# Layer norm LN1 computed by the up-projection's column blocks, with pieces laid between convolutions, and the sample's projections in the receptance's PSUM bank

## What was changed

LN1 is cut into blocks of 352, 352 and 320 columns and the 34-column block, and VectorE takes all tiles. The sums of the last output tile are made in halves. The third block and the sample's columns are normalised between the convolutions of the first up-projection chunks; each chunk waits only for the blocks that it reads. The first eight tiles of the up-projection go chunk by chunk. In the second group, the narrow products take the sample's 32 columns along, and the sample's products of key and value are made after the receptance's, in its bank; their weight tiles are held until then, and the loads into their slots are asked for at the receptance's round.

```diff
-HEAD = 6
+HEAD = 8
...
-        head = [(ft, 0) for ft in range(HEAD)] + [(ft, ci) for ft in range(HEAD) for ci in (1, 2)]
+        head = [(ft, ci) for ci in range(3) for ft in range(HEAD)]
...
+    LB = [(0, 352), (352, 352), (704, 320), (1024, TX)]
+    LORDER = (0, 3, 1, 2)
+
+    def sums_of(b):
+
+        return {0: (0,), 1: (0, 1), 2: (1,), 3: (2,)}[b]
...
-            c0, n = (OUTW - 1, GT - OUTW + 1) if narrow else (0, GT)
+            c0, n = (OUTW - 1, GT - OUTW + 1 + TS) if narrow else (0, GT)
...
-                r_.then_inc(*s.inc("pe_done", key, ("used", q)))
-                if gi == 1:
-                    pb, free = PS.take(("sp",) + key)
+                done = [("used", q)] if gi != 1 or nm not in ("k", "v") else []
+                if gi == 1 and nm == "r":
+
+                    for i, other in enumerate("kv"):
+                        q_ = RW_AT[(gi, other, u)]
+                        for kc in range(16):
+                            r_ = mm(pb[:, n + i * TS:n + (i + 1) * TS], wsl[q_ % NWB][:, kc, :], hT[:, kc, GT:GT + TS], kc == 0, kc == 15)
+                        done.append(("used", q_))
+                r_.then_inc(*s.inc("pe_done", key, *done))
+                if gi == 1 and nm == "lor0":
+                    pb, free = IP.take(("sp",) + key)
...
-        for bi in (0, 2, 1):
-            c0, n = BL[bi]
-            pm, free1 = ring.take(("m1", bi))
-            p2, free2 = ring.take(("m2", bi))
-            for w in s.need("pe", ("zs1", bi), ("zs2", bi), *free1, *free2): pe.wait_ge(*w)
-            mm(pm[:, 0:n], onesM[:], zs1[:, c0:c0 + n], True, True).then_inc(*s.inc("pe_done", ("m1", bi)))
-            mm(p2[:, 0:n], onesM[:], zs2[:, c0:c0 + n], True, True).then_inc(*s.inc("pe_done", ("m2", bi)))
+        for b in LORDER:
+            c0, n = LB[b]
+            pm, free1 = ring.take(("m1", b))
+            p2, free2 = ring.take(("m2", b))
+            for w in s.need("pe", *[("zs1", i) for i in sums_of(b)], *[("zs2", i) for i in sums_of(b)], *free1, *free2): pe.wait_ge(*w)
...
-                for w in s.need("pe", ("ld", "up", ft), ("h1x",), ("h1", 15, 0), *([("h1", 15, 1)] if ci else []), *free): pe.wait_ge(*w)
+                for w in s.need("pe", ("ld", "up", ft), *([("h1x",), ("h1", 15, 0)], [("h1", 15, 0), ("h1", 15, 1)], [("h1", 15, 1), ("h1", 15, 2), ("h1s",)])[ci], *free): pe.wait_ge(*w)
...
+            narrow = is_narrow(gi, nm)
             for w in s.need("act", key, *x_before("x", gi, nm, u)): act.wait_ge(*w)
-            act.activation(t1[:, 0:n], IP.at(key)[:, 0:n], AF.Identity, scale=m_).then_inc(*s.inc("act_done", ("t1",) + key))
+            pb = IP.at(key)
+            n = GT - OUTW + TS if narrow else GT - 1
+            r_ = act.activation(t1[:, 0:n], pb[:, 0:n], AF.Identity, scale=m_)
+            if narrow and nm == "r":
+                for i, other in enumerate("kv"):
+                    o_ = V_MU + tile_of(other, u)
+                    r_ = act.activation(t1[:, 128 + i * TS:128 + (i + 1) * TS], pb[:, n + 1 + i * TS:n + 1 + (i + 1) * TS], AF.Identity, scale=vec[:, o_:o_ + 1])
+            r_.then_inc(*s.inc("act_done", ("t1",) + key))
...
+        def mean1(b):
+            c0, n = LB[b]
+            for w in s.need("act", ("m1", b), ("zs2", 14, "main"), ("zs2", 0), ("zs2", 1)): act.wait_ge(*w)
+            act.activation(zsq[0][:, c0:c0 + n], ring.at(("m1", b))[:, 0:n], AF.Square).then_inc(*s.inc("act_done", ("zm2", b)))
+            act.copy(zmu[:, c0:c0 + n], ring.at(("m1", b))[:, 0:n]).then_inc(*s.inc("act_done", ("zmu", b), ("rd", ("m1", b))))
+
+        def inverse1(b):
+            c0, n = LB[b]
+            for w in s.need("act", ("zvar", b)): act.wait_ge(*w)
+            act.activation(zrs[:, c0:c0 + n], zrs[:, c0:c0 + n], AF.Ln, bias=LN_EPS, scale=1.0).then_inc(*s.inc("act_done", ("zln", b)))
+            for w in s.need("act", ("zln", b)): act.wait_ge(*w)
+            act.activation(zrs[:, c0:c0 + n], zrs[:, c0:c0 + n], AF.Exp, scale=-0.5).then_inc(*s.inc("act_done", ("zrs", b)))
+
+        def affine1(f, b):
+            c0, n = LB[b]
+            for w in s.need("act", ("zn1", f, b)): act.wait_ge(*w)
+            act.activation(h1T[:, f, 2 + c0:2 + c0 + n], Zt[f][:, c0:c0 + n], AF.Identity, bias=vec[:, V_L1B + f:V_L1B + f + 1],
+                           scale=vec[:, V_L1G + f:V_L1G + f + 1]).then_inc(*s.inc("act_done", ("h1", f, b)))
+
+        mean1(0)
+        inverse1(0)
+        for b in LORDER[1:]:
+            mean1(b)
+        for f in range(16):
+            affine1(f, 0)
+            if f in (1, 4, 7):
+                inverse1({1: 3, 4: 1, 7: 2}[f])
+        for f in range(16):
+            affine1(f, 1)
...
+        for i, (j, cis) in enumerate(pair_order(0)):
+            if 2 <= i < 6:
+                for f in range(4 * (i - 2), 4 * (i - 1)):
+                    affine1(f, 2)
+            gated(j, cis)
...
+                r_ = sample(pb[:, n + 1:n + 1 + TS], t1[:, n + 1:n + 1 + TS], t_, dst_s)
+                if nm == "r":
+                    for i, other in enumerate("kv"):
+                        r_ = sample(pb[:, n + 1 + (i + 1) * TS:n + 1 + (i + 2) * TS], t1[:, 128 + i * TS:128 + (i + 1) * TS], tile_of(other, u), xs_[other][:, u * TS:(u + 1) * TS])
...
+                if f == 15 and bi < 2:
+                    for w in s.need("dve", ("zr", f, bi), ("zs1", f - 1, "main")): dve.wait_ge(*w)
+                    dve.tensor_tensor(zs1[:, c0:c0 + n], zs1[:, c0:c0 + n], Zt[f][:, c0:c0 + n], ALU.add).then_inc(*s.inc("dve_done", ("zs1", bi)))
...
-        mine = [f for f in range(16) if f % 4 != 3]
+        def pieces(b, f0, f1):
+            for f in range(f0, f1 + 1):
+                if f < f1:
+                    centred(f, b)
+                if f > f0:
+                    scaled(f - 1, b)
+
+        def few(nm, t0, t1):
+
+            n, z = t1 - t0, Zx[:, :, t0:t1]
+            mu_, rs_ = (x[:, 1024 + t0:1024 + t1].unsqueeze(1).to_broadcast([128, 16, n]) for x in (zmu, zrs))
+            for w in s.need("dve", ("zmu", 3), ("zrs", 3), ("zqx",)): dve.wait_ge(*w)
+            dve.tensor_tensor(z, z, mu_, ALU.subtract).then_inc(*s.inc("dve_done", ("zx1", nm)))
+            for w in s.need("dve", ("zx1", nm)): dve.wait_ge(*w)
+            dve.tensor_tensor(z, z, rs_, ALU.mult).then_inc(*s.inc("dve_done", ("zx2", nm)))
+            for w in s.need("dve", ("zx2", nm)): dve.wait_ge(*w)
+            dve.tensor_tensor(z, z, b3(vec[:, V_L1G:V_L1G + 16], n), ALU.mult).then_inc(*s.inc("dve_done", ("zx3", nm)))
+            for w in s.need("dve", ("zx3", nm)): dve.wait_ge(*w)
+            dve.tensor_tensor(z, z, b3(vec[:, V_L1B:V_L1B + 16], n), ALU.add).then_inc(*s.inc("dve_done", ("zx4", nm)))
+            for w in s.need("dve", ("zx4", nm)): dve.wait_ge(*w)
+
         variance(0)
+        for f in range(17):
+            if f < 16:
+                centred(f, 0)
+            if f:
+                scaled(f - 1, 0)
+            if f == 1:
+                variance(3)
+            if f == 4:
+                variance(1)
+            if f == 6:
+                few("first", TS, TX)
+                dve.tensor_scalar(h1T[:, :, 0:2], Zx[:, :, TS:TX], flag[:, 0:1], None, ALU.mult).then_inc(*s.inc("dve_done", ("h1x",)))
+            if f == 7:
                 variance(2)
+        pieces(1, 0, 16)
...
-            for j, cis in pair_order(g):
+            for i, (j, cis) in enumerate(pair_order(g)):
+                if g == 0 and i == 2:
+                    few("sample", 0, TS)
+                    dve.memset(h1T[:, :, 1026:1028], 0.0)
+                    dve.tensor_copy(h1T[:, :, 1028:1028 + TS], Zx[:, :, 0:TS]).then_inc(*s.inc("dve_done", ("h1s",)))
+                if g == 0 and 2 <= i < 6:
+                    pieces(2, 4 * (i - 2), 4 * (i - 1))
...
-                if k == STEP[nm]:
+                if k == STEP["r" if gi == 1 else nm]:
...
+            for half in (0, 1) if f == 15 else (None,):
+                c0, n = (0, 1024) if half is None else BL[half]
+                for w in s.need("pool", ("zq", f) if half is None else ("zq", f, half), *([("zs2", f - 1, "main")] if f else [])): pool.wait_ge(*w)
...
-        for bi in (0, 1):
-            c0, n = BL[bi]
-            for f in range(3, 16, 4):
-                z = Zt[f][:, c0:c0 + n]
-                for w in s.need("pool", ("zmu", bi), ("zq", 15)): pool.wait_ge(*w)
-                pool.tensor_tensor(z, z, zmu[:, c0:c0 + n], ALU.subtract).then_inc(*s.inc("pool_done", ("zc1", f, bi)))
-                for w in s.need("pool", ("zc1", f, bi), ("zrs", bi)): pool.wait_ge(*w)
-                pool.tensor_tensor(z, z, zrs[:, c0:c0 + n], ALU.mult).then_inc(*s.inc("pool_done", ("zn1", f, bi)))
```

More of the change, by code:

```diff
@@ L61, in pair_order @@
     if g == 0:
-        head = [(j, (0,)) for j in range(HEAD // 2)] + [(j, (1, 2)) for j in range(HEAD // 2)]
+        head = [(j, (ci,)) for ci in range(3) for j in range(HEAD // 2)]
         return head + [(j, (0, 1, 2)) for j in range(HEAD // 2, 22)]
```

(123 more changed lines are left out.)

## The computation

```python
prev = jnp.concatenate([shift_prev, p_rw[:, :-1]], axis=1)
xs = p_rw + (prev - p_rw) * lp['mu']              # token shift of r, k, v and the low-rank inputs
...
m, kb, vb, wkv, sh = token_mixer(h, pos, csh, cw, ck, cv, lp)
h = layer_norm(ALPHA * h + m, ln1_g[l], ln1_b[l])  # LN1, over 2048 features
f, cb = conv_ffn(h, cf, lp)
h = layer_norm(ALPHA * h + f, ln2_g[l], ln2_b[l])

def conv_ffn(x, conv_prev, lp):
    up = x @ lp['w_up']
    ext = jnp.concatenate([conv_prev, up], axis=1)
    c = lp['conv_b']
    for i in range(CONV_W):
        c = c + ext[:, i:i + T] * lp['conv_w'][i]
    gate, val = c[..., :D_FF], c[..., D_FF:]
    y = (jax.nn.gelu(gate, approximate=False) * val) @ lp['w_down']
```

## The kernel as it stood

| what | value |
|---|---|
| median of 3 runs | 2567.46 us (2565.32 to 2567.89) |
| profiled execution | 2566.41 us; span of its slowest core 2564.8 us, the other cores from 2544.1 us |
| busy in the span: TensorE, VectorE, ScalarE, GpSimd | 83%, 54%, 42%, 24% |
| granted TensorE clock, by core | 0.911 to 0.923 |
| last output matmul starts, first up-projection matmul starts | 1524.44 us, 1567.52 us |
| second group's first and last sample eviction into xs_r | 307.7 us, 504.1 us (8 head pairs) |

### One profiled run, no edit

One profiled execution on the slowest core, in us unless ns is written; L12 is line 12 of the kernel. 1 busy time (PEld: TensorE's weight loads), 2 busy tenths in 40 slices (PEclk: granted clock), 3 DMA queues, 4 the chain that ended last, 5 costly groups with the idle time before them and its releaser, 6 DMA issues.

```text
span 2564.8 us, 59887 instructions; the slowest of 8 cores (2544.1 to 2564.8 us)
## 1 busy us (share of the span) xinstructions
PE 2124.4 (83%) x23158; PEld 1277.5 (50%) x23352; DVE 1378.8 (54%) x2904; ACT 1079.8 (42%) x2108; POOL 626.6 (24%) x711
## 2 busy tenths in 40 slices
PE   1767777778887788867897985999999999999994
PEld 0334444444444444443443443666666666666662
DVE  2556565546555555643564347666641166666457
ACT  2666566555654555532454115333310033333124
POOL 0333233324332333312343346000001100001000
PEclk9889898879888998958996997999999999999997
DMA  5332344333322232262000332444434544444544
GB/s 125 82 77 44 83 85 82 69 77 76 84 43 51 51 59 50 37 143 42 6 1 3 66 64 57 82 75 75 67 61 71 95 76 72 74 74 63 107 81 145
DMA packets 62134, 177.90 MB, mean 69 GB/s; under 512 B 11968, under 2 KB 20832, under 8 KB 58880
## 3 DMA queue, kind: packets, MB, share of 16 engines
q0 software_dynamic: 41088, 139.15, 31.8%
q1 hardware_dynamic: 20768, 34.93, 4.1%
HBM read 300.40 MB, written 12.79 MB: 122 GB/s over the span
## 4 chain that ended last, share of the span: by engine, by line
PE 68%; DVE 10%; ACT 10%; issue 8%; POOL 2%; DMA 1%; DVEq 0%; ACTq 0%; SPq 0%; POOLq 0%
PE pIPa L711 11%; PE pIPb L711 11%; PE pVB L711 10%; PE pPS L711 8%; PE pVA L711 6%; PE pVC L711 6%; PE pR L711 5%; PE pVB L712 3%; PE pVA L712 3%; PE pR L712 2%; DVE WT L1657 2%; PE pVC L712 2%; ACT WT L1245 1%; ACT P L1344 1%; DMA S_s<-swkv_in 1%
## 5 line engine op out<-in xcount | busy, mean ns | idle before, releaser
L711 PE MATMUL pIPa<-hT,wsl 128*128 128x512 bf16 (+1 forms) x725 | 190.9, 398 | 16.9 <-issue 10.3
L711 PE MATMUL pVB<-h1T,wsl 128*128 128x354 bf16 (+1 forms) x1056 | 165.8, 314 | 32.6 <-ACT h1T L1404 32.6
L711 PE MATMUL pIPb<-hT,wsl 128*128 128x512 bf16 (+1 forms) x676 | 174.1, 387 | 15.4 <-issue 9.5
L1657 DVE TENSOR_TENSOR WT<-pVB,WT 128x512 bf16<-128x512 f32 (+1 forms) x131 | 89.3, 682 | 152.7 <-PE pVB L712 140.8
L2013 POOL DMA_DIRECT2D wsl<-w_up x88 | 46.6, 532 | 505.0 <-PE pVB L711 121.8
L711 PEld LDWEIGHTS pVB<-h1T,wsl 128*128 128x128 bf16 x1056 | 102.6, 97 | 91.0 <-issue 33.4
L712 PE MATMUL pVA<-Lk,WT 64*64 64x64 bf16 (+1 forms) x2624 | 75.7, 199 | 80.3 <-ACT WT L1245 78.2
L1999 POOL DMA_DIRECT2D wsl<-w_rw x98 | 58.2, 594 | 312.4 <-PE pIPa L711 131.4
L712 PEld LDWEIGHTS pVA<-Lk,WT 64*64 64x64 bf16 (+1 forms) x2624 | 58.8, 113 | 137.6 <-issue 137.1
L711 PEld LDWEIGHTS pIPa<-hT,wsl 128*128 128x128 bf16 x800 | 70.9, 105 | 101.5 <-issue 53.3
L2080 POOL TENSOR_TENSOR S_p<-St,PC 128x256 f32<-128x256 f32 x64 | 53.0, 829 | 273.9 <-DVE St L1688 265.3
(11 more groups left out here) (583 smaller groups left out, 5246.4 us busy)
## 6 DMA issues: line engine op xcount, KB each, us to landing
wsl<-w_rw POOLq DMA_DIRECT2D x98, 512.0 KB, 5.4
wsl<-w_up POOLq DMA_DIRECT2D x88, 512.0 KB, 5.1
wsl<-w_dn POOLq DMA_DIRECT2D x64, 352.0 KB, 5.5
xt<-xseq SPq DMA_DIRECT2D x16, 1024.0 KB, 6.2
wsl<-w_out POOLq DMA_DIRECT2D x16, 512.0 KB, 6.1
wab<-w_att POOLq DMA_DIRECT2D x5, 1024.0 KB, 20.4
h1T<-w_dn POOLq DMA_DIRECT2D x12, 352.0 KB, 16.7
y_main<-RB SPq DMA_DIRECT2D x8, 352.0 KB, 2.6
```

The lines of the kernel that those rows point to most:

```text
L711: return pe.matmul(out, lhsT, rhs, start=start, stop=stop)
L1657: dve.tensor_tensor(dst, c3(VB.at(("B", k) + K)[:, :], NCH)[:, :, 64:64 + C], WT[(k - 1) % 2][:, :, 1, 0:C], ALU.add).then_inc(*s.inc("dve ...
```

## Expected

TensorE was taken to bound the second half, so an earlier up-projection start would reach the end almost in full. Sum: 2567.5 - 18 (LN1) - 5 (sample's products) = 2544.5 us, range 2534 to 2554.

## On the chip

The edit hardly moved the run time (-0.37%).

The changed kernel takes 2556.52 us (median; 2566.28 us for the kernel before, timed beside it): a ratio of 0.9963, 95% interval 0.9951 to 0.9975, so it is faster by 9.5 us, between 6.4 and 12.6. The forecast was 23 us, with a range of 13.5 to 33.5: the side was right, the size more than twice too large. Some executions of every kernel are longer, with the cores of a die at a lower granted clock: the medians are over all executions, while the ratios, intervals, means and differences leave those out.

What follows compares the result with a forecast made beforehand.

Steps and rivals of the forecast that it cites:

- The earlier start: LN1 ahead of the up-projection: smaller first block, all on VectorE, 0.43 us a piece, starts the up-projection 21 us sooner.
- 18 were forecast: Net gain at LN1 and the up-projection, in us, after the earlier start and a new TensorE wait of 6 us.
- The new wait of 6 us: Up-projection after 16 tiles: TensorE done by 1586.2, third block's last piece near 1592.4, so it waits 6 us.
- The sample's products: Second group of tokens: ten separate products (0.6 us each) and shared-bank waits (6.3, 4.7 us) go; 5 us of 17 counted.
- a risk: Second group: weights held until the receptance; next value weights asked for some 7 us before use, landing in 5.4 us.
- The way to the other side: Loads 3 us late in each of eight units, third-block wait 20 us, clock falling: about 2575 us; slower given 0.03.

## Review

### Why the prediction had the right side and over twice the size

**Main cause.** The change gains 9.5 us where 23 were forecast, since more than half of what the earlier start gained was lost again behind it, and the sample's part brought nothing measurable. The up-projection starts 20.9 us earlier (22.17 us after the last output matmul instead of 43.08), but then TensorE waits 1.22, 2.86 and 9.05 us for LN1's third block and for PSUM banks, 13.13 us against 2.58 before. Of this, 5 us came from an order in ScalarE's program: with the evictions of up-projection tiles put ahead of the gain and bias of the third block, the 17th tile started 5.0 us earlier and the kernel took 16.7 us less than the kernel before (0.9935, 0.9913 to 0.9957). LN1's part alone made the kernel 7.7 us faster (0.997, 0.9954 to 0.9985) where 18 were forecast, and the sample's part alone left the time unchanged (0.9997, 0.9983 to 1.001) where 5 were.

**The earlier start: right.** Forecast was a start 21 us sooner, from 0.43 us a piece (a piece is one subtraction or multiplication of a tile's block); the trace has pieces of 352 columns 0.43 to 0.44 us apart and a start 20.9 us sooner. From the first variance to the start the forecast counts 17.9 us, of which the terms that it names (13.8 for the pieces, 2.3 for other work, 0.6 for the last eviction) make 16.7; the trace has 18.25 us. No run separates the parts of the 20.9 us. By the two traces 3.8 us are the earlier variance; 32 pieces that are each 0.17 us shorter are an estimate of 5.3 us; the rest, some 12 us, is the smaller block of few columns and VectorE working alone. In the kernel before, a VectorE piece of 512 columns took 1.75 us beside GpSimd's own tiles, and 0.68 us once GpSimd had paused:

```profile
1538.96 1.75 DVE L1855 TENSOR_TENSOR Zt<-Zt,zs 128x512 f32<-128x512 f32 x1
1540.12 1.71 POOL L2159 TENSOR_TENSOR Zt<-Zt,zs 128x512 f32<-128x512 f32 x1
...
1553.36 0.68 DVE L1861 TENSOR_TENSOR Zt<-Zt,zsq 128x512 f32<-128x512 f32 x1
```

The Trainium skill states in "SBUF — State Buffer" (section "SBUF: two separate sides") that a VectorE instruction with two SBUF inputs and a GpSimd one that reads SBUF exclude each other from a shared port pair, each for a whole instruction. These rows fit that; how long one side can be held is another matter, and the last section has a row on it.

**The new wait of 6 us: the step that failed.** The third block was priced as VectorE work only: convolutions of 3.0 us a pair, pieces between them, its last piece, and with it the 17th tile, 68.0 us after the last output matmul. The tile started after 75.92. Idle time of VectorE waiting for ScalarE makes 7.7 us: 1.42, 0.86 and 0.84 us in the first two pairs, and 1.53 us in each of three steps ahead of the last piece. Another 1.3 us lie between the end of VectorE's last piece and the start of the tile, and VectorE's own work took some 1.1 us less than forecast (the remainder): 7.9 us in all. ScalarE runs its program in order, and the eviction that the next convolution needs stood behind the gain and bias of the last LN1 tile. Moving it up took the idles of 1.53 us away and the tile came 5.0 us earlier. Doing the third block in one go, ahead of all convolutions, left one wait of 7.59 us in place of 13.13 and cut the stretch from the last output matmul to the end from 1033.1 to 1027.2 us. So the handovers between two in-order engines made the wait some 5 us longer than it had to be; VectorE's work, the same in all three, sets most of the 7.59 and 8.28 us that are left in the two altered kernels, where the forecast had 6.

**A cost left out: the clock after the wait.** The forecast's sum has no term for it. After idling 9.05 us, TensorE ran the next tile at a granted clock of 0.50, the 1.2 GHz level, 4.57 us to the next start instead of 2.41: 2.2 us. After waits of 1.22 and 2.86 us it stayed at 1.00. The Trainium skill states in "TensorE: Matmul & The Clock Gate" (section "Wait — 56ns, not 53.3ns?") that at this level matmuls start as far apart as their columns divided by 1.2 GHz. For 16 matmuls of 356 columns that is an estimate of 4.75 us; the trace has 4.57, and 4.70 in the kernel with ScalarE's order changed, so it agrees within 4%.

These two close the sum: 18 forecast, less 7.9, less 2.2, leaves 7.9. The traces show 7.3 on the slowest cores and 8.0 as a mean of the eight.

**The sample's products: right where they are, not at the end.** 5 us were forecast. The second group indeed takes 251.6 us instead of 256.7 (mean of eight cores in the profiles), and the waits for the shared bank fell from 14.0 to 6.0 us. Yet with this part alone the time is unchanged (0.9997, 0.9983 to 1.001), and the mean core gains 2.7 us. So the step that failed here is that a gain in the second group would reach the end. The weights that are held until the receptance do arrive late, which the forecast named as a risk: in two waits, 7.4 us in all, in the changed kernel, and in three, 13.9 us in all, with the sample's part alone, not one in each of the eight units. The gain is gone behind the group: from the start of the third group to attention the cores take 633.4 us before, and 637.0 to 638.9 us in all four profiles of kernels that have the sample's part, where cores of one profile differ by some 4 us (standard deviation). The code there is the same, and why it takes longer stays open. Those are single profiles. Over all runs the mean core gains 12.1 us with the whole change (2556.9 to 2544.8, in different runs) and 7.3 with LN1's part alone, so beside LN1's part the sample's may be worth up to 4.8 us to the mean core.

**The way to the other side** (a third block that costs 20 us, with late loads in each unit) did not come: 13.13 us was the total of the waits. That it would be faster, given 0.94, came true.

### What to carry to other kernels

When work is laid between other work on one engine, write out the order on the engine that hands results back, too: here an eviction placed behind the last interleaved tile cost 1.53 us in each step, though ScalarE had idle time to spare. Then compare with the plain order: even with that put right, the interleaving was no faster than doing the block in one go. A stall ahead of a saturated stage is worth its length only if the next data come in time, so follow the buffers and blocks until TensorE has run past the last of them, and add the slow stretch after a wait as long as those of 7 to 9 us here. A part that speeds up the cores by little is judged by the mean of their spans as well as by the slowest one, and it may be worth nothing in the time that counts.

### What was not expected of the hardware

The granted clock in five stretches of the changed kernel (columns: us; busy time of TensorE, weight loads, VectorE, ScalarE, GpSimd; granted clock; DMA share; GB/s):

```profile
1545.80:1549.90 4.10, 4.10 (x16) 2.17 (x17) 4.10 (x11) 3.00 (x5) 0.00 (x0) 0.57 0.89 178
1577.80:1580.00 2.20, 2.20 (x16) 1.39 (x16) 1.99 (x5) 0.35 (x1) 0.00 (x0) 1.00 0.00 0
1580.00:1590.40 10.40, 7.54 (x50) 4.53 (x48) 8.56 (x20) 5.68 (x10) 0.00 (x0) 1.00 0.00 0
1599.60:1604.00 4.40, 4.40 (x16) 2.20 (x17) 3.10 (x6) 2.15 (x5) 0.00 (x0) 0.50 0.04 6
1606.60:1620.00 13.40, 13.40 (x91) 8.58 (x90) 8.34 (x23) 5.04 (x9) 3.17 (x6) 1.00 1.00 185
```

The slow stretch is not of one length: after waits of 9.05, 7.59 and 7.26 us it cost 2.2, 2.7 and 2.9 us over the first two tiles (their starts against a pitch of 2.40 to 2.41 us). The first stretch above is the up-projection's first tile, after 13.40 us of idling: its granted clock was 0.57.

In the kernel before, one GpSimd instruction of LN1 ran beside VectorE ones that were issued back to back, and took 20.61 us where its neighbours later took 1.27:

```profile
1556.24 20.61 POOL L2161 TENSOR_TENSOR Zt<-Zt,zsq 128x512 f32<-128x512 f32 x1 [7.74 <-ACT zsq L1399]
1576.81 1.27 POOL L2159 TENSOR_TENSOR Zt<-Zt,zs 128x512 f32<-128x512 f32 x1
```

Some thirty pieces of VectorE started while it stood there. It ended at 1576.85, 1.1 us after the last of them (1575.71), about the time that it takes alone, and ScalarE's next tile waited for it until 1576.94. GpSimd did its share of the second block, all but one instruction, only once VectorE had finished, and with that came the old wait of 2.58 us. So the two engines took turns in the first block, but not here; why one was held through so many instructions of the other is not shown.
